# A reciprocal in four pieces, one weight split in halves, and later silus in the tail of a mixer

### What does this kernel compute?

```python
def layer_norm(x, g, b):
    xf = x.astype(jnp.float32)
    mu = jnp.mean(xf, axis=-1, keepdims=True)
    var = jnp.mean(jnp.square(xf - mu), axis=-1, keepdims=True)
    y = (xf - mu) * lax.rsqrt(var + EPS)
    return (y * g.astype(jnp.float32) + b.astype(jnp.float32)).astype(x.dtype)

def conv_module(u, prm):
    ...
    y = layer_norm(y, prm["conv_ln_g"], prm["conv_ln_b"])
    return jax.nn.silu(y)

def even_mixer(hl, hc, prm, ctx_out, ropes):
    ...
    att_l = latent_attention(mla_q(pl, prm, rope_mla), k_l, v_l, k_c, v_c).reshape(B, S, -1)
    conv_l = conv_module(pl[..., EVEN_CONV_OFF:], prm)
    ol = jnp.concatenate([att_l, conv_l], axis=-1) @ prm["w_out"]
    ...
```

### Which lines change?

- The reciprocal of the convolution norm's root, one instruction over 128 x 512 in step 23, becomes four over 128 x 128, in steps 23 to 26. The four scalings with it move from steps 24 to 27 to steps 29 to 32.
- Of the output product's weight units, two were split in the head loop, in steps 28 and 31. Now only the first is, in halves of 1024 columns: ScalarE's copies in steps 25 and 26, VectorE's subtractions in steps 27 and 28. The second unit is split in the output product's own stage, behind the copies of its source, by code that is there already (`add_product_of_parts`, with one unit ready instead of two).
- The four silus move from steps 32 (one), 33 (two) and 34 (one) to steps 33 (two) and 34 (two).

```diff
--- before.py
+++ after.py
@@ -1243,8 +1243,8 @@
     + [(c, n - d) for n in range(14, CONV_W) for c, d in ((2, 0), (3, 14))] + [(3, n) for n in range(CONV_W - 14, CONV_W)]
 TAPS_OF_UNIT = (11, 13, 13, 13, 12, 13, 2)
 TAPS_OF_STEP = (2,) * (HEAD_LOGITS + 3) + (1,) * 16
-CONV_MEAN, CONV_VARIANCE, CONV_SCALED = 17, 22, 23
-HEAD_AHEAD = {28: 0, 31: 1}
+CONV_MEAN, CONV_VARIANCE, CONV_ROOT, CONV_SCALED = 17, 22, 23, 28
+OUT_HIGH, OUT_LOW = (25, 26), (27, 28)
 
 
 def even_mixer(k, w, gain, shift):
@@ -1252,7 +1252,9 @@
     nc = k.nc
     spec, heads, out = k.spec("in0"), k.spec("heads0"), k.spec("out0")
     first, ready = spec.start, k.ahead[spec.name]
-    k.ahead[out.name] = 2
+    k.ahead[out.name] = 1
+    out_part, out_slot = k.parts[k.part_of[out.start]], k.slots[out.start % RING]
+    out_halves = [slice(n * WIDE // 2, (n + 1) * WIDE // 2) for n in range(2)]
     width, n_conv = HD + MLA_ROPE, 4
     names = ("scaled", "shifted", "normed", "padded", "gains_landed", "columns", "tables", "tables_chained", "gated", "glued", "tapped",
              "latents_squared", "latents_added", "latent_roots", "latents_inverted", "latents_scaled", "latents_turned", "latents_placed",
@@ -1726,17 +1728,22 @@
                 for h in range(1, N_HEAD_JOBS // 2, 2):
                     if s == turn_slot(2 * h + 1) + 2 and h < N_HEAD_JOBS // 2 - 1:
                         place(h)
-                if s in HEAD_AHEAD:
-                    split_high(k, act, 0, out.start + HEAD_AHEAD[s])
+                if s in OUT_HIGH:
+                    half = out_halves[OUT_HIGH.index(s)]
+                    act.wait_ge(k.weights_ready[out.start % RING], out.ready[0])
+                    act.wait_ge(k.unit_done, k.part_before[out.start] + 1)
+                    last = nc.scalar.activation(out_part[0][:, half], out_slot[:, half], ACT.Copy)
+                    if s == OUT_HIGH[1]:
+                        last.then_inc(k.high_done, 1)
                 if CONV_MEAN < s <= CONV_MEAN + n_conv:
                     c = s - CONV_MEAN - 1
                     act.wait_ge(t["centred"].sem, t["centred"].base + c + 1)
                     nc.scalar.activation(conv_squares[c], acc[c], ACT.Square).then_inc(t["conv_squared"].sem, 1)
-                if s == CONV_SCALED:
+                if s == CONV_ROOT:
                     act.wait_ge(t["conv_variance"].sem, t["conv_variance"].base + 1)
                     nc.scalar.activation(conv_inverse, k.psum[:, 1, :], ACT.Sqrt, bias=k.eps[:, 0:1]).then_inc(t["conv_root"].sem, 1)
                 if s >= N_HEAD_JOBS:
-                    for c in ((0,), (1, 2), (3,), (), ())[s - N_HEAD_JOBS]:
+                    for c in ((), (0, 1), (2, 3), (), ())[s - N_HEAD_JOBS]:
                         gate_conv(c)
             place(N_HEAD_JOBS // 2 - 1)
 
@@ -1860,18 +1867,23 @@
                         norm_group(n)
                 if f < len(TAPS_OF_STEP):
                     taps(min(TAPS_OF_STEP[f], len(TAPS) - at_tap))
-                if s in HEAD_AHEAD:
-                    split_low(k, dve, 0, out.start + HEAD_AHEAD[s])
+                if s in OUT_LOW:
+                    half = out_halves[OUT_LOW.index(s)]
+                    dve.wait_ge(k.high_done, k.split_order[out.start] + 1)
+                    last = nc.vector.tensor_tensor(out_part[1][:, half], out_slot[:, half], out_part[0][:, half].bitcast(F32), ALU.subtract)
+                    if s == OUT_LOW[1]:
+                        last.then_inc(k.split_done, 1)
                 if CONV_MEAN <= s < CONV_MEAN + n_conv:
                     c = s - CONV_MEAN
                     dve.wait_ge(t["conv_mean"].sem, t["conv_mean"].base + 1)
                     nc.vector.tensor_tensor(acc[c], acc[c], k.psum[:, 1, :], ALU.subtract).then_inc(t["centred"].sem, 1)
-                if s == CONV_SCALED:
+                if CONV_ROOT <= s < CONV_ROOT + 4:
+                    piece = conv_inverse[:, (s - CONV_ROOT) * P:(s - CONV_ROOT + 1) * P]
                     dve.wait_ge(t["conv_root"].sem, t["conv_root"].base + 1)
-                    nc.vector.reciprocal(conv_inverse, conv_inverse).then_inc(t["conv_inverse"].sem, 1)
+                    nc.vector.reciprocal(piece, piece).then_inc(t["conv_inverse"].sem, 1)
                 if CONV_SCALED < s <= CONV_SCALED + n_conv:
                     c = s - CONV_SCALED - 1
-                    dve.wait_ge(t["conv_inverse"].sem, t["conv_inverse"].base + 1)
+                    dve.wait_ge(t["conv_inverse"].sem, t["conv_inverse"].base + 4)
                     nc.vector.scalar_tensor_tensor(acc[c], acc[c], column(k.vec, k.vec_at["ln_g"] + c), conv_inverse,
                                                    ALU.mult, ALU.mult).then_inc(t["conv_normed"].sem, 1)
             dve.sem_inc(k.banks_free, spec.n + heads.n)
@@ -1882,7 +1894,7 @@
                         summed=8, root=8, inverse=8, head_normed=8, turned=8, evicted=16, v_placed=4, scored=N_HEAD_JOBS,
                         maxed=N_HEAD_JOBS, exped=N_HEAD_JOBS, inverted=N_HEAD_JOBS, scaling=N_HEAD_JOBS, probs_turned=N_HEAD_JOBS,
                         copied=N_HEAD_JOBS, weighted=N_HEAD_JOBS // 2, placed=N_HEAD_JOBS // 2, conv_mean=1, centred=n_conv,
-                        conv_squared=n_conv, conv_variance=1, conv_root=1, conv_inverse=1, conv_normed=n_conv).items():
+                        conv_squared=n_conv, conv_variance=1, conv_root=1, conv_inverse=4, conv_normed=n_conv).items():
         t[name].close(n)
```

### Where does the old version spend its time?

One profiled execution on the slowest core, in us unless ns is written; L12 is line 12 of the kernel. 1 busy time (PEld: TensorE's weight loads), 2 busy tenths in 40 slices (PEclk: granted clock), 3 DMA queues, 4 the chain that ended last, 5 costly groups with the idle time before them and its releaser, 6 DMA issues. The chain is left out here.

```text
span 3424.1 us, 51000 instructions
## 1 busy us (share of the span) xinstructions
PE 3239.0 (95%) x20294; PEld 2878.2 (84%) x20294; DVE 1977.5 (58%) x2541; ACT 1420.1 (41%) x2342; POOL 193.0 (6%) x151
## 2 busy tenths in 40 slices
PE   5999999889999999999889999999999999999999
PEld 4878777468787788877579999899999999999898
DVE  4776759747777633344445555555455555655654
ACT  3333334643333322234344444355444444464443
POOL 1000011000000100020000100300000102100000
PEclk7999999989999999999999999999999999999999
DMA  7566632026666323332136656553556565544564
GB/s 221 157 181 181 168 94 78 13 68 180 176 192 179 104 83 108 87 92 89 47 100 181 176 154 183 158 161 100 151 149 186 166 183 153 171 125 114 166 182 130
DMA packets 769419, 478.27 MB, mean 140 GB/s; under 512 B 37973, under 2 KB 746164, under 8 KB 769092
## 3 DMA queue, kind: packets, MB, share of 16 engines
q1 hardware_dynamic: 767200, 474.88, 48.9%
q10 hardware_dynamic: 2020, 0.64, 0.1%
HBM read 474.40 MB, written 1.05 MB: 139 GB/s over the span
## 5 line engine op out<-in xcount | busy, mean ns | idle before, releaser
L533 PE MATMUL psum<-normed,weights_part 128*128 128x256 f32 (+1 forms) x11616 | 1829.6, 319 | 39.3 <-DVE normed L808 11.6
L533 PEld LDWEIGHTS psum<-normed,weights_part 128*128 128x128 f32 x11616 | 1657.4, 193 | 196.1 <-issue 42.1
L519 DVE TENSOR_TENSOR weights_part<-weights,weights_part 128x2048 fp32r<-128x2048 f32 (+1 forms) x413 | 885.7, 2147 | 614.7 <-ACT weights_part L511 614.4
L511 ACT ACTIVATE weights_part<-weights 128x2048 fp32r<-128x2048 f32 (+1 forms) x413 | 738.5, 1791 | 655.9 <-PE psum L533 417.3
L533 PE MATMUL psum<-hidden,weights_part 128*128 128x256 f32 (+1 forms) x4224 | 680.9, 323 | 0.4 <-DVE hidden L821 0.4
L533 PEld LDWEIGHTS psum<-hidden,weights_part 128*128 128x128 f32 x4224 | 614.5, 190 | 62.1 <-DVE hidden L821 0.8
L1003 DVE SCALAR_TENSOR_TENSOR stage<-weights,cond,stage 128x768 f32<-128x768 f32 x294 | 281.0, 1018 | 0.0
L406 POOL TENSOR_TENSOR square<-square,rinvs 128x256 f32<-128x256 f32 (+1 forms) x39 | 65.1, 1669 | 2797.0 <-ACT rinvs L391 2795.4
L725 ACT ACTIVATE rinvs<-psum 128x256 f32<-128x256 f32 (+1 forms) x88 | 39.8, 452 | 212.3 <-PE psum L533 212.3
L533 PE MATMUL psum<-weights_part,normed 128*128 128x256 f32 x960 | 119.1, 285 | 0.0
L533 PEld LDWEIGHTS psum<-weights_part,normed 128*128 128x128 f32 x960 | 116.3, 192 | 2.6 <-issue 2.5
(11 more groups left out here) (441 smaller groups left out, 2445.0 us busy)
## 6 DMA issues: line engine op xcount, KB each, us to landing
weights<-in_l_ffn_w_in SPq DMA_DIRECT2D x176, 512.0 KB, 5.1
weights<-in_ffn_w_gu SPq DMA_DIRECT2D x176, 512.0 KB, 5.0
weights<-in_l_mod_w SPq DMA_DIRECT2D x168, 384.0 KB, 3.3
weights<-in_w_in SPq DMA_DIRECT2D x34, 1024.0 KB, 5.2
weights<-in_w_gate SPq DMA_DIRECT2D x64, 512.0 KB, 5.4
weights<-in_l_ffn_w_out SPq DMA_DIRECT2D x64, 384.0 KB, 4.1
weights<-in_ffn_w_down SPq DMA_DIRECT2D x64, 384.0 KB, 3.9
weights<-in_l_ffn_w_out SPq DMA_DIRECT2D x64, 320.0 KB, 3.3
```

The lines of the kernel that those rows point to most:

```text
L511: k.nc.scalar.activation(k.parts[part][0][:, W], k.slots[slot][:, W], ACT.Copy).then_inc(k.high_done, 1)
L519: k.nc.vector.tensor_tensor(k.parts[part][1][:, W], k.slots[slot][:, W], k.parts[part][0][:, W].bitcast(F32), ALU.subtract).then_inc(k.spl ...
L533: mm = k.nc.tensor.matmul(to, left[a], right[b], start=first and n == 0, stop=last and n == len(PASSES) - 1)
```

### How long did it take before?

| | before |
|---|---|
| median of 3 runs | 3415.0 us (3414.61 to 3420.14) |
| the profiled execution's own time | 3425.85 us |
| its span in the profile | 3424.1 us |
| mean granted TensorE clock | 0.969 of full speed |
| TensorE matmuls busy | 3239.0 us (95%) |
| VectorE busy | 1977.5 us (58%) |
| ScalarE busy | 1420.1 us (41%) |
| GpSimd busy | 193.0 us (6%) |

### What did the forecast say?

TensorE was taken to pace the mixer's head loop: 2.4 + 2.64 + 3.62 + 1.66 - 1.0 - 0.7 = 8.6 us, perhaps 1 us more. Carried to the end, 3415.0 - 9.5 = 3405.5 us, range 3401 to 3411.

### Faster or slower?

About level: a run takes 0.22% less time than it did.

| | before | after |
|---|---|---|
| median of 20 runs | 3418.94 us | 3412.65 us |
| lowest and highest | 3414.61, 3428.38 us | 3405.2, 3421.9 us |
| ratio, 95% interval | | 0.9978 [0.9970, 0.9985] |
| profiled span | 3424.1 us | 3410.6 us |
| mean granted clock | 0.969 | 0.972 |

The kernel became faster, by 6.3 us in the medians and by 7.5 us by the ratio (0.0022 x 3419). The base moved too: the 3415.0 us known before were the median of three runs, and 20 runs give 3418.94 us.

A forecast was written before the change was run, and what follows sets the result against it.

The forecast's parts named there:

- The base: Time of the kernel before from which the forecast gain was subtracted: 3415.0 us.
- The reciprocal: Mixer's head loop: cut in four, it gives back some 2.4 us of TensorE's 3.06 us of idle time.
- a slow weighting after it: Weighting matmuls in the mixer's head loop: a second slow weighting goes away, perhaps 1 us more gained.
- The split of the second weight unit: Moved behind the copies of the mixed source, under the output product's first 52 matmuls of 13.65 us: free.
- The halves of the first unit's split and the reciprocal's pieces: On VectorE in head-loop steps: halves about 1.15 us each, pieces about 0.84 us, nearly no slack; charged 1 us together.
- The waits behind the two splits: Head loop: TensorE's idle times behind the splits of output units 0 and 1 go away, 2.64 and 3.62 us.
- the slow weighting behind the second: Eight weighting matmuls after unit 1's split take 3.60 instead of 1.94 us, taken for lower clock; 1.66 us gained.
- The silus with their table load: Standing together ahead of the last copy of turned probabilities, they were charged 0.7 us.
- The sum for the stretch: Terms for the mixer's head loop added: 8.6 us gained, perhaps 1 us more from a second slow weighting.
- serial with everything behind it, so the gain should reach the end: From the mixer's stretch to the kernel's end: the gain arrives whole, 3415.0 - 9.5 = 3405.5 us.

### Why the time fell, but less than forecast

The prediction was 3405.5 us, a gain of 9.5 us, with a range of 3401 to 3411 us. The time became 3412.65 us, a gain of 6.3 us in the medians (ratio 0.9978 [0.9970, 0.9985], 7.5 us by it). The direction was right; the time lies 1.65 us above the range.

**The main cause of the gain: TensorE's waits in the mixer's tail.** From the square root's table load to the output product's first matmul the stretch fell from 42.86 to 31.74 us, and from 42.51 to 31.66 us in a second pair of traces: 11.0 us in the mean. In the first pair TensorE's idle time there fell from 12.6 to 5.4 us, and its matmuls took 3.9 us less, with a mean granted clock of 0.95 instead of 0.88 over the stretch. With the splits changed alone it took 36.15 us, so the splits carry 6.5 us, and the reciprocal with the silus 4.5 us.

- *The reciprocal*, cut in four, was to give back 2.4 of TensorE's 3.06 us of idle time. It did: 0.66 us are left. About 1 us more was hoped for from a slow weighting after it; it fell from 3.22 to 1.94 us, which is 1.3 us.
- *The split of the second weight unit* was called free under the output product. It is: it runs from 686.61 to 690.83 us while TensorE goes on working, and TensorE's wait at the product's start is 2.60 us as before.
- *The halves of the first unit's split and the reciprocal's pieces* were charged 1.0 us, since VectorE's steps looked full. That charge was wrong. Two steps with a piece (0.95 us) or a half (1.22 us) on VectorE in each take 4.66 us, the same as two steps without them in the kernel before (665.86 to 670.52 us).
- *The waits behind the two splits*, 2.64 and 3.62 us, are gone as forecast, and so is the slow weighting behind the second (1.66 us). But the matmuls behind the first split were slow as well: three groups took 1.12, 1.92 and 1.01 us where like ones otherwise take 0.60, 1.02 and 0.60 us. Those 1.8 us went too, and the sum had no term for them.
- *The silus with their table load* were charged 0.7 us. That was too little: TensorE waits 1.88 us for the last copy behind them, where it waited 0.69 us before, and the last weighting takes 3.37 us instead of 1.94, together 2.6 us. With the splits changed alone and the silus in their old steps the wait was 2.36 us, so the new order is the better one by 0.5 us once the splits are out of the way. The load itself takes 1.28 us in the trace. The Trainium skill (ScalarE: Activation LUTs, What ACT_TABLE_LOAD costs) names 1283 ns for it, which agrees, and a drain of 1380 ns with it, of which this trace shows nothing: the load starts 0.01 us after the copy ahead of it ends, and the silu 0.02 us after the load.

The sum for the stretch, 8.6 us and perhaps 1 us more, was thus too small, against 11.0 us: a charge that didn't come (1.0 us) and a gain that was left out (1.8 us) outweigh the silus, which cost 1.9 us more than charged. With the 1.3 us of the weighting behind the reciprocal, 8.6 + 1.0 + 1.8 - 1.9 + 1.3 = 10.8 us.

**The step that failed: "serial with everything behind it, so the gain should reach the end".** This is the step by which the forecast carried the stretch's gain whole to the kernel's end. The stretch is serial, but the work behind it doesn't take a fixed time. The stage behind it, which is the output product and the second feed-forward, took 448.7 us in both traces of the kernel before and 452.7 and 452.9 us in those of the changed one. It holds two TensorE stalls of 3.4 us, in which TensorE waits for VectorE. Before, the granted clock stayed at full (2.4 GHz) behind them; after the change it fell to half (1.2 GHz), for 6.8 us behind the first and 3.4 us behind the second, while the stalls kept their length. The following stage took 1.9 us longer too, with 3.4 us more at the low clock. Together that gives back 4.1 + 1.9 = 6.0 us of the 11.0 us in these traces.

**What makes the clock fall there is the moment at which the stalls come.** With one copy of ScalarE added at the start of the output stage, 0.4 us, and nothing else altered, the changed kernel ran the same stage in 448.7 us, with the clock at full behind both stalls. The kernel before, delayed by 0.7 us in the same place, showed two such falls and took 453.2 us for it. Each of the two was traced once. The strongest rival, that a kernel which rests less is granted less clock later, doesn't explain it: 12 us of rest added to the changed kernel left both falls and a stage of 453.1 us. The Trainium skill (TensorE: Matmul & The Clock Gate, What's actually happening) says that the activity window behind this clock is free-running and doesn't reset when a kernel starts. The traces agree with it: in the two of the changed kernel the first recorded fall of the granted clock comes 22.95 and 20.93 us behind the first instruction. Why both kernels that were traced twice still repeated their pattern in the feed-forward isn't shown.

**The level.** The forecast started from a base that was too low. 3.9 of the 7.15 us by which the absolute time was missed lie in the base, 3415.0 us from three runs where 20 give 3418.94 us, and 3.2 us in the gain. Either miss alone would have left the time inside the range: the measured 6.3 us off 3415.0 us give 3408.7 us, and the forecast 9.5 us off 3418.94 us give 3409.4 us.

**What stays open.** The stages counted give 11.0 - 6.0 = 5.0 us, and the two comparisons 5.2 and 6.3 us in the medians, 6.5 and 7.5 us by the ratios. The last stage took 1666.5 and 1667.0 us in the traces of before and 1661.9 and 1662.0 us after, so the traced executions end 9.5 us apart in the mean, more than the medians do. Over all eight traces that stage lies between 1659.6 and 1668.5 us, in no order that follows the change, so no part of it is counted here.

How much of the clock's cost reaches the whole isn't shown either. The granted clock of whole executions had a mean of 0.9721 in 23 of the kernel before, 0.9712 in 11 of the changed one and 0.9726 in 9 with the 0.4 us delay, which is the order that the stage would give, by steps little above the scatter of these means (0.0003 to 0.0004). But the kernel before had 0.9721 with the 0.7 us delay (11 executions) and 0.9722 without it (19), though it took 3.1 us more by the ratio (1.0009 [1.0000, 1.0018]). Its trace has less time at the low clock in the last stage (72.0 us against 82.7 and 86.6 us), so the 3.1 us aren't shown to come from the two falls. And the changed kernel's gain from the 0.4 us delay is seen in the stage alone and not in the whole time (ratio 0.9980 against 0.9981).

### What carries over to other kernels?

Long operations of helper engines in a software pipeline are best cut to pieces that fit the slack of one step, or moved under a product that doesn't need them; both worked here, and each is read from TensorE's idle time behind the operation and from the slow matmuls after it. A gain of a few microseconds in the middle of a long kernel shifts all that follows, and here that changed when TensorE's clock fell: compare the length of the unchanged stages behind it, too, before you call the remainder noise or contention. Where such a stage changed, delay it by half a microsecond as a control; and take the base from enough runs, as three were 3.9 us off here.

### What was not expected of the hardware?

- The same stall of 3.41 us was followed by 0, 3.4 or 6.8 us at the low clock, depending on when it came. Four kernels showed a fall behind both such stalls (the changed one; the same with 12 us more of rest; the one with the splits changed alone; the kernel before delayed by 0.7 us) and two behind none (the kernel before; the changed one delayed by 0.4 us), and both kernels that were traced twice repeated their pattern.
- Extra work made a stage shorter: 0.4 us of copy ahead of the output product took 4.1 us off the stage that holds it and the feed-forward.
- A quarter of the reciprocal costs 0.95 us, where a quarter of 3.35 us would be 0.84 us.
